# Attention's sums by DMA into columns, GLA's exponentials a level earlier, gate pieces given out anew

**Trace summary.** One profiled execution on the slowest core, in us unless ns is written; L12 is line 12 of the kernel. 1 busy time (PEld: TensorE's weight loads), 2 busy tenths in 40 slices (PEclk: granted clock), 3 DMA queues, 4 the chain that ended last, 5 costly groups with the idle time before them and its releaser, 6 DMA issues. The chain is left out here.

```text
span 2606.4 us, 34986 instructions
## 1 busy us (share of the span) xinstructions
PE 2246.7 (86%) x14310; PEld 1970.0 (76%) x14310; DVE 973.3 (37%) x1653; ACT 651.2 (25%) x1160; POOL 194.0 (7%) x282
## 2 busy tenths in 40 slices
PE   5996968888768968779986399999999999999598
PEld 5995844444556757578875299999999999999476
DVE  4203646665465465454337511111111111112354
ACT  3211223443323332243331111111111111112254
POOL 0112100000000000000000000000011000000000
PEclk9998979999888988889997599999999999999799
DMA  3212310000312311263330566767667676773221
GB/s 130 96 63 89 104 40 23 11 8 10 101 35 71 106 53 49 92 195 111 132 104 25 222 214 242 249 230 261 246 228 250 221 260 223 255 248 127 81 82 61
DMA packets 188420, 348.55 MB, mean 134 GB/s; under 512 B 14480, under 2 KB 66576, under 8 KB 187056
## 3 DMA queue, kind: packets, MB, share of 16 engines
q1 hardware_dynamic: 169760, 283.54, 30.9%
q0 software_dynamic: 18576, 63.85, 7.7%
HBM read 292.95 MB, written 54.39 MB: 133 GB/s over the span
## 5 line engine op out<-in xcount | busy, mean ns | idle before, releaser
L1870 PE MATMUL ps<-e_x,e_raw 128*128 128x160 f32 x4096 | 561.4, 300 | 0.0
L1870 PEld LDWEIGHTS ps<-e_x,e_raw 128*128 128x128 f32 x4096 | 558.8, 191 | 0.6
L1870 PE MATMUL ps<-e_h,e_raw 128*128 128x160 f32 x2048 | 298.3, 300 | 0.0
L1870 PEld LDWEIGHTS ps<-e_h,e_raw 128*128 128x128 f32 x2048 | 281.5, 190 | 1.8
L156 PE MATMUL ps<-act_hi,gt_hi 128*128 128x512 f32 (+1 forms) x384 | 144.4, 376 | 15.3 <-DVE gt_lo L273 15.3
L1956 ACT ACTIVATE aff_hidden<-ps 128x160 f32<-128x160 f32 x128 | 39.0, 304 | 472.3 <-PE ps L1870 472.3
L1976 DVE TENSOR_TENSOR aff_hidden<-ps,aff_hidden 128x160 f32<-128x160 f32 x128 | 41.6, 325 | 287.5 <-ACT aff_hidden L1956 287.5
L1984 DVE TENSOR_SCALAR e_y_s<-ps,gate_s 128x256 f32<-128x256 f32 x64 | 31.0, 484 | 307.3 <-PE ps L1910 307.3
L796 PE MATMUL ps<-a_p,v_ones 128*128 128x512 f32 (+1 forms) x288 | 141.2, 573 | 2.7 <-DVE a_at L829 2.7
L157 PE MATMUL ps<-act_lo,gt_hi 128*128 128x512 f32 (+1 forms) x384 | 138.3, 360 | 0.0
L158 PE MATMUL ps<-act_hi,gt_lo 128*128 128x512 f32 (+1 forms) x384 | 137.7, 359 | 0.0
(11 more groups left out here) (285 smaller groups left out, 4019.6 us busy)
## 6 DMA issues: line engine op xcount, KB each, us to landing
e_raw<-in_w_gate_e SPq DMA_DIRECT2D x32, 2048.0 KB, 7.6
e_raw<-in_w_up_e SPq DMA_DIRECT2D x32, 2048.0 KB, 10.7
e_raw<-in_w_down_e SPq DMA_DIRECT2D x32, 2048.0 KB, 7.6
w_raw<-in_w_blk SPq DMA_DIRECT2D x10, 1024.0 KB, 5.0
w_raw<-fm_scratch SPq DMA_DIRECT2D x80, 128.0 KB, 3.8
w_raw<-in_w_blk SPq DMA_DIRECT2D x16, 512.0 KB, 4.4
fm_scratch<-g_fm_out POOLq DMA_DIRECT2D x32, 256.0 KB, 2.3
tm_scratch<-tm_out POOLq DMA_DIRECT2D x50, 128.0 KB, 2.0
```

Source lines behind the costliest of these rows:

```text
L1870: last = pe.matmul(ps[:, bank, 0:CAP], raw[slot][:, k, cols], src[:, k, :], start=(k == 0), stop=(k == KT - 1))
```

**Old kernel.**

- median of 3 runs: 2607.08 us (2605.11 to 2607.33)
- profiled execution: 2607.91 us, span 2606.4 us, mean granted TensorE clock 0.937
- busy share of the span: PE 86%, DVE 37%, ACT 25%, POOL 7%
- attention's products: about 368 to 664 us
- GLA's stage: about 672 to 1,089 us
- DMA: 348.55 MB, mean 134 GB/s

**Task.**

```
h = rms_norm(x); proj = h @ w_in                  # q, k, v, GLA's q, k, v, r, low-rank gates, merge gates
o_attn = gqa_attention(aq, ak, av)                # 8 query heads, 2 key/value heads, head width 64
o_gla  = gla_branch(lq, lk, lv, lr, laf, lab)     # 4 heads, dk 64, dv 128, chunks of 64, both directions
x = x + (sigmoid(gate_a) * (o_attn @ w_attn_up) + sigmoid(gate_l) * (o_gla @ w_gla_up)) @ w_out
x = x + expert_choice_ffn(rms_norm(x))            # 16 experts
x = x + sigmoid(rms_norm(x) @ w_ple_gate) * (p @ w_ple_proj); out = rms_norm(x)
```

**Modification.** Attention:

- `close` is now one ACT copy of the whole output bank (128 x 512 or 128 x 256) into one of three SBUF buffers `a_o`; this frees the bank. SP then sends one row of sums by a DMA into 128 partitions x 4 (or 2) columns.
- Three steps later (`to_cols`) DVE takes the reciprocal of those columns; SP stores them to a DRAM scratch, waits, and loads them back, broadcast over 64 partitions.
- Seven steps after the close (`to_row`) DVE multiplies, SBUF by SBUF, in place, and SP stores the result.
- The maxima, rows and builds stand at other steps, listed in the diff. `build` is two parts two steps apart.

GLA:

- ACT's `level(l)` now makes the exps of level l + 1 (level 0 makes both its own and level 1's); at the last but one it makes the exps for the state. So they stand ahead of the evictions of the gate groups that belong to level l's `fill`.
- The weights of `fill` are new. With them, head pair 0 has 19 pieces before the preludes (19 before the change), none between or behind them (19 before), then 9, spread 0, 10, spread 1, 28 (before: spread 0, 11, spread 1, 11), and 65 in the six levels (69 before). Head pair 1 has 4 (8), 0 (19), 10 and 10 ahead of the spreads and 28 behind (before 11 and 12 behind them), and 65 (68) in the levels.

```diff
-        this_head = {3: [4], 4: [5], 5: [6], 6: [7], 12: [8, 9]}
-        next_head = {13: [0], 14: [1], 15: [2], 16: [3]}
-        row_at = {first_of[1] - 1: 1, 12: 2}
-        NEXT_ROW = NS - 1
+        BUILD = 4
+        this_head = {1: [4], 2: [5], 3: [6], 4: [7], 7: [8], 8: [9]}
+        next_head = {10: [0], 11: [1], 12: [2], 13: [3]}
+        row_at = {6: 1, 10: 2}
+        NEXT_ROW = 15
+        TO_COLS, TO_ROW = 3, 7
...
+        closed_at = {n * NS + last_of[u] + LAG: n * NU + u for n in range(HEADS) for u in range(NU)}
...
         # SP
+            def close(unit):
+                sp.wait_ge(S["o_read"], unit + 1)
+                sp.dma_start(sums[:, unit % 2, 0:w // P], o[row:row + 1, unit % OB, 0:w].rearrange("o (p j) -> o p j", p=P)).then_inc(sums_in[unit % 2], 16)
+            def to_cols(unit):
+                sp.wait_ge(S["inv_done"], unit + 1)
+                sp.dma_start(core.inv[b, 0:w].rearrange("(p j) -> p j", p=P), inv_cols[:, b, 0:w // P]).then_inc(inv_out[b], 16)
+                sp.wait_ge(inv_out[b], 16 * use + 16)
+                sp.dma_start(inv[o_rows(n), b, 0:w], core.inv[b, 0:w].partition_broadcast(HD)).then_inc(inv_in[b], 16)
+            def to_row(unit):
+                sp.wait_ge(S["o_done"], unit + 1)
+                sp.dma_start(core.up_in[n // 2, rows_of(n), at_q:at_q + w], o[o_rows(n), unit % OB, 0:w]).then_inc(o_stored[unit % OB], 16)
...
         # DVE
-                dve.reciprocal(rs[r, 0:w], o[sum_rows(n)]).then_inc(S["rs_done"], 1)
-                dve.tensor_tensor(at[:, unit % 2, 0:w], o[r], rs[r, 0:w], ALU.mult).then_inc(S["o_read"], 1)
+            def to_cols(unit):
+                dve.wait_ge(sums_in[b], 16 * use + 16)
+                dve.reciprocal(inv_cols[:, b, 0:w // P], sums[:, b, 0:w // P]).then_inc(S["inv_done"], 1)
+            def to_row(unit):
+                dve.wait_ge(inv_in[b], 16 * use + 16)
+                dve.tensor_tensor(o[rows, unit % OB, 0:w], o[rows, unit % OB, 0:w], inv[rows, b, 0:w], ALU.mult).then_inc(S["o_done"], 1)
...
         # ACT
+            def close(unit):
+                act.wait_ge(S["pv_done"], unit + 1)
+                act.activation(o[:, unit % OB, 0:w], ps[:, O_BANK + unit % 2, 0:w], ACT.Copy).then_inc(S["o_read"], 1)
...
         # GLA's walk (weights of fill)
-                fill(4 if hp else 10)
+                fill(4 if hp else 16)
                 for d in range(2):
                     prelude(hp, d)
-                    fill(5)
                 for d in range(2):
+                    fill(8)
                     spread(hp, d)
-                    fill(6)
+                fill(24)
                 for l in range(NL):
                     level(hp, l)
-                    fill(6)
+                    fill(9)
...
         # GLA, ACT
+            def level(hp, l):
+                if l == 0:
+                    spread_level(hp, 0)
+                if l < NL - 1:
+                    spread_level(hp, l + 1)
+                elif l == NL - 1:
+                    act.wait_ge(S["lvl_mm"], (hp * (NL + 1) + NL - 1) * NQ)
+                    for d, out in ((0, kl[0]), (1, ql[0])):
+                        act.wait_ge(S["lvl_diff"], 2 * (hp * (NL + 1) + NL) + d + 1)
+                        act.activation(out, diff[d], ACT.Exp, scale=-gs).then_inc(S["dk_exp"], 1)
```

More of the change, by code:

```diff
@@ L696, in stage_attention, with walk @@
         sum_rows = lambda n: slice((1 - kv_of(n)) * HD, (2 - kv_of(n)) * HD)
-        def walk(build, largest, row, score, value, close):
-            build(0)
+        closed_at = {n * NS + last_of[u] + LAG: n * NU + u for n in range(HEADS) for u in range(NU)}
+        unit_of = lambda unit: (unit // NU, unit % NU)
+        def walk(build, largest, row, score, value, close, to_cols, to_row):
+            build(0, 0)
+            build(0, 1)
             for m in row_tiles[0]:
@@ L703, in walk @@
             row(0, 0)
-            for n in range(HEADS):
-                for s in range(NS):
+            for at in range(HEADS * NS + LAG + TO_ROW):
+                n, s = divmod(at, NS)
+                if n < HEADS:
                     score(n, s)
[L707 to L724, removed]
+                if LAG <= at < HEADS * NS + LAG:
+                    value(*divmod(at - LAG, NS))
+                if at in closed_at:
+                    close(closed_at[at])
+                if at - TO_COLS in closed_at:
+                    to_cols(closed_at[at - TO_COLS])
+                if at - TO_ROW in closed_at:
+                    to_row(closed_at[at - TO_ROW])
+                if n >= HEADS:
+                    continue
+                if s in (BUILD, BUILD + 2) and n + 1 < HEADS:
+                    build(n + 1, (s - BUILD) // 2)
+                for m in this_head.get(s, []):
+                    largest(n, m)
+                if s in row_at:
+                    row(n, row_at[s])
+                for m in next_head.get(s, []) if n + 1 < HEADS else []:
+                    largest(n + 1, m)
+                if s == NEXT_ROW and n + 1 < HEADS:
+                    row(n + 1, 0)
         def skip(*_):
@@ L798, in value, with build @@
                     last.then_inc(S["pv_done"], 1)
-            walk(skip, largest, row, score, value, skip)
+            walk(skip, largest, row, score, value, skip, skip, skip)
         @block.vector
         def _(dve):
-            def build(n):
+            def build(n, part):
+                if part == 0:
+                    return
                 r = rows_of(n)
-                dve.wait_ge(S["q1_done"], n + 1)
+                dve.wait_ge(S["q1_done"], 2 * n + 1)
                 if n == 0:
@@ L838, in build @@
                     act.wait_ge(S["s_done"], (n - 1) * NS)
+                    act.wait_ge(S["mx_done"], (n - 1) * NM)
                     act.wait_ge(S["q2_done"], n - 1)
[L840 to L841 removed]
+                first = (r.start + part * HD) % P
+                act.activation(q1[n % 2][first:first + HD, :], qt[r, n // 2, :], ACT.Copy).then_inc(S["q1_done"], 1)
             def row(n, u):
@@ L855, in score @@
                 act.activation(p[:, use % NP, 0:w], ps[:, S_BANK + use % NP, 0:w], ACT.Exp, scale=SCALE).then_inc(S["exp_done"], 1)
-            walk(build, skip, row, score, skip, skip)
+            def close(unit):
+                n, u = unit_of(unit)
+                _, w, _, _ = UNITS[u]
+                act.wait_ge(S["pv_done"], unit + 1)
+                if unit >= OB:
+                    act.wait_ge(o_stored[unit % OB], 16 * (unit // OB))
+                act.activation(o[:, unit % OB, 0:w], ps[:, O_BANK + unit % 2, 0:w], ACT.Copy).then_inc(S["o_read"], 1)
+            walk(build, skip, row, score, skip, close, skip, skip)
 def stage_gla(core, ah, al, tiles, split_up):
```

93 lines of the change are left out of this document (49 added, 44 removed).

**After the run.** The edit saved 3.8% of the run time.

The changed kernel takes 2508.03 us (median; 2507.23 to 2508.52), the kernel before 2606.31 beside it: 0.9623 of the time, 95% interval 0.9606 to 0.9639. The forecast was 2502, with 2478 to 2542 as its range.

What follows compares the result with a forecast made beforehand. PE bounds attention, with VectorE behind each maximum; in GLA, PE waits for turns delayed by ScalarE's order. Attention -38 (-42.5 + 4.5) and GLA -67 make -105 on 2607.9: 2502.9, taken as 2502; range 2478 to 2542.

Steps and rivals of the forecast that it cites:

- A head of attention: Attention: a new steady head, summed step by step from PE's issue, takes 29.8 us, 5.8 less than before.
- The three in series: Attention, each unit: sums, inverse out and inverse in at 2.1, 2.1 and 2.2 us, all hidden except at the end.
- the prediction's own list: Signs of being wrong: DVE idle on attention DMAs, exps over 1 us later than the differences, or level products of 4 us.
- Rivals 3 and 5: Attention's DMAs take 3.8 us each: +24, 2526, chance 0.12; or 7 us or more: 2614 at 7.5, chance 0.02.
- The slack of 8.45 us a head: Attention: subtracted from three DMA times to price a head's stalls, 3 us at 3.8 each, 13 at 7.2.
- The gap behind attention: Attention's end: nothing hides the DMA chain, including about 2.5 us for unit 22's DMAs going first; +4.5 us.
- The levels: GLA: with exps ahead VectorE bounds a level at 8.85 us, plus 1.22 per low part; -40 and -34.4 us.
- rival 2: GLA's levels: the clock stays down, PE needs some 12 us a level; +31 us, 2533, chance 0.14.
- Rival 4: GLA's levels: ACT stands in an eviction awaiting the buffer's store, each level gains half; +35 us, 2537, chance 0.08.
- The starts of the pairs: GLA before the levels: preludes back to back, PE idle 4.7 us for tile 2; pair 0 +6.6, pair 1 -0.9.
- the same sum: GLA, pair 1's start: pair 0's reckoning repeated, with tile 10 wanted when it is ready; -0.9 us.
- the prediction's prices: GLA's gate pieces on PE: 0.7 us for a 512-wide piece, 0.36 for a 256-wide one.

Runs made afterwards that it cites:

- the direct end: Changed kernel, but attention's last two units close by a wide reciprocal from the bank, without the three transfers: 2502.10 us (0.9595).
- the wide reciprocal: Changed kernel, but attention closes a unit as before, by a wide reciprocal on DVE, with maxima, rows and builds at new steps: 2552.66 us (0.9785).
- the old places: Changed kernel with the sums through columns kept, but maxima, rows and builds at their old steps: 2537.99 us (0.9728).
- tile 2's low part early: Changed kernel, but VectorE makes gate tile 2's low part ahead of the second spread: 2506.47 us (0.9609).
- run 12: Not a follow-up run: the words say that TensorE in the changed kernel had just executed 12 products of 32 rows, in 4.99 us.
- new pieces with old exps: Changed kernel, but ACT's exps stand behind the evictions as before, with the new weights of fill kept: 2574.73 us (0.9869).
- attention only: Changed kernel's attention stage, with the GLA stage as before the change: 2578.28 us (0.9882).
- the old pieces with exps ahead: Changed kernel, but with the old weights of fill and the new order of the exps kept: 2506.22 us (0.9603).
- the parted preludes: Changed kernel, but half of each weight of eight stands behind a prelude, so gate pieces come between the two preludes: 2517.95 us (0.9654).

**Why the prediction was right.**

The direction, its two sources and the total came out: -99.4 us against -105. The total owes something to misses of both signs, which is luck: attention gave 5.6 us less than forecast and pair 1's start 4.7 less, the levels gave 3.7 more. These are the steps.

**A head of attention.** Forecast 29.8, measured 30.44. The steps without a row stand: 461.19 - 459.87 is the forecast 1.33, and maxima 2.10 us apart (447.39, 449.49). Mis-sized were two of the steps with a row, 456.83 - 455.06 = 1.77 for 1.63 and 463.99 - 461.19 = 2.80 for 2.6, and the step behind the first row, 458.44 - 456.83 = 1.61 for 1.45: 0.5 of the 0.64. The six steady heads make 3.8 of the 3.5 us by which attention missed.

**The DMAs.** The three in series were put at 2.1 + 2.1 + 2.2 = 6.4 and take 2.0 + 1.4 + 3.1 = 6.5. The sum is right by two errors: the small one out is quicker, the broadcast to 64 partitions slower than the store of the same 128 KB (2.3). The one out of a head's last unit, which follows a broadcast in the queue, takes 2.8. VectorE waits 0.43 to 1.80 us a head at the first unit's multiply. By the prediction's own list, VectorE idle on a DMA was a sign of being wrong; it cost nothing that shows, since no maximum stands behind it. The Trainium skill's "DMA: Bandwidth & Descriptors" (Specifications) asks for 512 B a piece for line rate; here runs of 16 B cost nothing visible at 2 KB, and the slow one of the three was the large one. Rivals 3 and 5, which needed 3.8 and 7 us for each of the three, are thereby out. The slack of 8.45 us a head in their prices was given without its working and was not tried.

**The gap behind attention.** Forecast +4.5 (its terms sum to 12.2 - 7.5 = 4.7), measured +6.6, and the direct end took 6.6 back (17.03 to 10.44). The mis-sized term is unit 23's inverse going out, 2.1 forecast and 5.2 measured, while unit 22's broadcast was under way. The wait of unit 23 for SP's other DMAs, in turn, was shorter than its 2.5: its reciprocal was done at 627.10 and its DMA went in at 628.53.

**The levels.** Forecast -40 and -34.4, measured -42.2 and -35.9. (Pair 1's sum has a slip: 6 x 8.85 + 3 x 1.22 is 56.8 and not 56.1, so it should read -33.7.) VectorE is the bound, as forecast: a level is 8.76 us for 8.85 (707.38 - 698.62), and the low parts cost 1.1 each, with 1.64 of idle for a late high part where 2 were forecast. The 1.4 for a slow first level did not come: its products took 4.22 us (3.87 in pair 1), but the next turn needs only the exps, which ScalarE had done. All later levels' products took 2.50. Products at 2.50 us behind 0.26 and 1.84 us of idle refute rival 2, and with it what the Trainium skill's "TensorE: Matmul & The Clock Gate" (A second HAM failure mode) would have made of such small gaps. Rival 4 is out too: no turn of a later level waits for its exps on VectorE (the rows at 707.38 and 719.02 have no idle ahead).

**The starts of the pairs.** Pair 0: +6.8 for +6.6, by parts that missed both ways. The prediction's times are laid beside the trace from the first gate product on (674.62 there, 641.58 here). TensorE came to the end of tile 1's pieces after 36.6 us and not 34.4 (709.0 - 674.62): the granted clock was 0.83 in 660 to 670, which is 1.7 us, and the first 9 us of the stage ran at 0.69 where the kernel before had 0.80, which is 1.0. So the stall at tile 2 was 2.95 and not 4.7. The 18 pieces behind it took 13.5 us (681.14 to 694.64) and not 14.8. From the last piece to the products of the first level it was 6.93 and not 5.9 (734.4, the end of the turn, less 728.5). The four differences sum to 0.2.

Pair 1: +5.3 for +0.6, the largest miss. 0.9 of it lies ahead of the first prelude (72.3 us from pair 0's last turn, before 71.4), where 1.5 were forecast. The other 4.3 lie between that prelude and the first turn, 39.1 us for 34.8, where the forecast has -0.9 by "the same sum". That term failed. TensorE is never idle in this stretch, so what sets it is TensorE's own work, and the new weights put 48 pieces there where 42 stood. At the prediction's prices 24 pieces are 16 x 0.7 + 8 x 0.36 = 14.1 us; with 4.7 for the preludes and the 4.0 measured from the last piece to the turn, 48 of them make an estimated 36.9, so +2.1 before any word of the clock. The granted clock of 0.50 in 832 to 838 adds to that, but less than its 3 us of slow work: the kernels with the same GLA function and attention as before, with the wide reciprocal or with the old places have only half as long a fall behind the preludes and take 37.7 us, 1.4 less, while the direct end, with a fall as long, takes 39.1. With tile 2's low part early the clock does not fall there at all, and the stretch is 37.7 too, with 1.15 of idle for a low part. So the fall costs about 1.4 of the 4.7.

What stays open: why the clock falls behind the preludes at all; the last section has the cases.

**What to carry to other kernels.**

When one engine's wide operation stands between another's short ones, taking it away and moving the short ones are one change: here each alone gained 3 us and lost 11, both together gained 33. Put the work that the next round waits for ahead of what only empties a buffer, and expect the next wait to be that buffer. A chain of small DMAs that is free in the steady state has its whole length to pay at the end of the stage; close the last units without it.

**What the runs showed of the hardware.**

The granted clock of TensorE fell to 0.50 (1.2 of 2.4 GHz) in 832 to 838 us, though it is recorded as busy for 6.00 of 6.00 us there and as idle nowhere in the 30 us ahead. It had just run 12 products of 32 rows in 4.99 us:

```profile
827.52 4.99 PE L1102 MATMUL ps<-g_diff,g_w_lora 32*128 32x512 f32 x12
```

At the same place in pair 0 the window of 660 to 670 has 0.83, also fully busy. But the 12 products are not enough for it. Of the nine kernels here that run both preludes back to back, 18 cases, the clock fell right behind them in 16. It did not in pair 1 of two kernels, new pieces with old exps and tile 2's low part early. The latter, with its 12 products at 825.30 to 829.86:

```profile
826.00:832.00 6.00, 6.00 (x21) 3.51 (x21) 3.78 (x5) 2.52 (x2) 0.00 (x0) 1.00 0.69 218
832.00:838.00 6.00, 5.95 (x38) 5.28 (x37) 0.71 (x1) 5.93 (x7) 0.54 (x1) 1.00 0.31 94
```

With 4, 5 or 9 pieces of 128 rows between the preludes (the kernel before, attention only, the old pieces with exps ahead, and the parted preludes) it fell in none of 8 cases, with 3 pieces not in the one case, with 2 narrow pieces it did. The recorded busy time may hide something, too: six of these products, 2,560 columns, take 2.41 us at full clock, 0.94 ns a column, where a piece's products start 0.12 us apart at 256 columns, 0.47 ns a column. Whether it is the 32 rows, this pace or the number in a row that lets the clock fall was not tried apart.

A DMA of 1 KB that went into the queue 0.56 us behind a broadcast of 128 KB took 5.2 us, and the broadcast itself 5.6 where 3.1 was the median; a DMA of 2 KB just ahead of them took 1.4.
